# Column sums and diagonals in blocks of 92 tokens in place of 46

### Which function is being tuned?

```python
    s = jnp.einsum('bhtd,bhsd->bhts', qc, kc) * jnp.exp(dm - m_t[..., None])
    ...
    den = jnp.sum(s, axis=-1) + inter * jnp.einsum('bhtd,bhd->bht', qc, n)
    h = num / jnp.maximum(jnp.abs(den), jnp.exp(-m_t))[..., None]
...
    h = jax.nn.sigmoid(o.astype(f32)).reshape(B, T, H, Dh) * h.transpose(0, 2, 1, 3)
    h = h * lax.rsqrt(jnp.mean(h * h, axis=-1, keepdims=True) + EPS)
```

### What does the change do?

The window's 368 tokens are 8 blocks of 46 (two grid rows of 23). The denominators' and norms' sums, the masks' exponentials `em_t`, and both scaled identities now go by 4 blocks of 92. The selection matrix `msel` gets a block of zeros on either side, and each pair of 46-token products for the exponentials accumulates into one block of 92 partitions.

```diff
+TWO = 2 * DIAG
+NB = NCX // 2
...
-        msel = const("msel", [P, DIAG])
+        msel = const("msel", [P, 3 * DIAG])
...
-        r_den = r("r_den", [DIAG, 2, NCX, DIAG])
-
-        r_rms = r("r_rms", [DIAG, NCX, DIAG])
+        r_den = r("r_den", [TWO, 2, NB, TWO])
+
+        r_rms = r("r_rms", [TWO, NB, TWO])
...
                 for j in range(NCX):
-                    ins = pe.matmul(pair[0:DIAG, 1, j * 2 * HEADS:(j + 1) * 2 * HEADS], msel[:], cols[:, 2, NCC + j, :],
-                                    start=True, stop=True)
+                    b, second = divmod(j, 2)
+                    at_ = DIAG * (1 - second)
+                    ins = pe.matmul(pair[0:TWO, 1, b * 2 * HEADS:(b + 1) * 2 * HEADS], msel[:, at_:at_ + TWO],
+                                    cols[:, 2, NCC + j, :], start=(second == 0), stop=(second == 1))
...
-                    for j in range(NCX):
+                    for j in range(NB):
                         for d in range(2):
-                            ins = pe.matmul(dst[0:DIAG, 4 * j + 2 * d:4 * j + 2 * d + 2], p_sum[:, d, j * DIAG:(j + 1) * DIAG],
+                            ins = pe.matmul(dst[0:TWO, 4 * j + 2 * d:4 * j + 2 * d + 2], p_sum[:, d, j * TWO:(j + 1) * TWO],
                                             ones[:, 0:2], start=True, stop=True)
...
-                    ins = pe.matmul(dst[:, 0:NW], ones[0:DIAG, :], flat(r_den[:, job[2]]), start=True, stop=True)
+                    ins = pe.matmul(dst[:, 0:NW], ones[0:TWO, :], flat(r_den[:, job[2]]), start=True, stop=True)
...
-                    for j in range(NCX):
-                        ins = pe.matmul(dst[0:DIAG, 2 * j:2 * j + 2], h2[:, 0, j * DIAG:(j + 1) * DIAG], ones[:, 0:2],
+                    for j in range(NB):
+                        ins = pe.matmul(dst[0:TWO, 2 * j:2 * j + 2], h2[:, 0, j * TWO:(j + 1) * TWO], ones[:, 0:2],
                                         start=True, stop=True)
...
-                    ins = pe.matmul(dst[:, 0:NW], ones[0:DIAG, :], flat(r_rms[:]), start=True, stop=True)
+                    ins = pe.matmul(dst[:, 0:NW], ones[0:TWO, :], flat(r_rms[:]), start=True, stop=True)
...
-                    dve.tensor_tensor(r_den[:], own_column.unsqueeze(1).unsqueeze(1).to_broadcast([DIAG, 2, NCX, DIAG]),
-                                      den_t[:].rearrange("p c d -> p d c").unsqueeze(3).to_broadcast([DIAG, 2, NCX, DIAG]),
+                    dve.tensor_tensor(r_den[:], own_column.unsqueeze(1).unsqueeze(1).to_broadcast([TWO, 2, NB, TWO]),
+                                      den_t[:].rearrange("p c d -> p d c").unsqueeze(3).to_broadcast([TWO, 2, NB, TWO]),
                                       ALU.mult).then_inc(ring_of(job).out(job), 1)
...
     msel = np.where((s == t) & np.tile(inside, ROWS_CH)[None, :], 1.0, 0.0)
+    msel = np.concatenate([0 * msel, msel, 0 * msel], axis=1)
```

More of the change, by code:

```diff
@@ L332, in program @@
         dn = r("dn", [P, 2, NW])
-        em_t = r("em_t", [DIAG, NCX, 2 * HEADS])
-        den_t = r("den_t", [DIAG, NCX, 2])
-        rms_t = r("rms_t", [DIAG, NCX])
+        em_t = r("em_t", [TWO, NB, 2 * HEADS])
+        den_t = r("den_t", [TWO, NB, 2])
+        rms_t = r("rms_t", [TWO, NB])
         r = Region(KV, KV + 4 * size([P, D]))
@@ L1057, in gate_rows @@
                 for j in range(NCX):
-                    pe.matmul(pair[0:2 * HEADS, 0, j * DIAG:(j + 1) * DIAG], cols[:, 1, NCC + j, :], msel[:], start=True,
-                              stop=True)
+                    pe.matmul(pair[0:2 * HEADS, 0, j * DIAG:(j + 1) * DIAG], cols[:, 1, NCC + j, :], msel[:, DIAG:TWO],
+                              start=True, stop=True)
                 for j in range(NCX):
-                    ins = pe.matmul(pair[0:DIAG, 1, j * 2 * HEADS:(j + 1) * 2 * HEADS], msel[:], cols[:, 2, NCC + j, :],
-                                    start=True, stop=True)
+                    b, second = divmod(j, 2)
+                    at_ = DIAG * (1 - second)
+                    ins = pe.matmul(pair[0:TWO, 1, b * 2 * HEADS:(b + 1) * 2 * HEADS], msel[:, at_:at_ + TWO],
+                                    cols[:, 2, NCC + j, :], start=(second == 0), stop=(second == 1))
                 ins.then_inc(RA.done, 1)
@@ L1521, in _ @@
                     pair = RA.wait(act, job)
-                    act.activation(em_t[:].rearrange("p c r -> p (c r)"), pair[0:DIAG, 1, 0:NCX * 2 * HEADS], ACT.Exp, scale=-1.0
+                    act.activation(em_t[:].rearrange("p c r -> p (c r)"), pair[0:TWO, 1, 0:NB * 2 * HEADS], ACT.Exp, scale=-1.0
                                    ).then_inc(em_set, 1)
@@ L1624, in between @@
                     dst = ring_of(job).wait(act, job)
-                    act.activation(rms_t[:], dst[0:DIAG, 0:2 * NCX:2], ACT.Sqrt, scale=1.0 / DH, bias=eps[0:DIAG]
+                    act.activation(rms_t[:], dst[0:TWO, 0:2 * NB:2], ACT.Sqrt, scale=1.0 / DH, bias=eps[0:TWO]
                                    ).then_inc(ring_of(job).out(job), 1)
@@ L2045, in q_conv_of @@
                 last.then_inc(q_conv, 1)
-            own_column = ident[0:DIAG, 0:DIAG]
+            own_column = ident[0:TWO, 0:TWO]
             def diagonals(h):
@@ L2067, in between @@
                     floor = em_t[:].rearrange("p c (d h) -> p c d h", h=HEADS)[:, :, :, h - 1]
-                    den = dst[0:DIAG, 0:4 * NCX:2].rearrange("p (c d) -> p c d", d=2)
+                    den = dst[0:TWO, 0:4 * NB:2].rearrange("p (c d) -> p c d", d=2)
                     dve.scalar_tensor_tensor(den_t[:], den, -1.0, floor, ALU.mult, ALU.max)
@@ L2100, in between @@
                     dve.drain()
-                    dve.tensor_tensor(r_rms[:], own_column.unsqueeze(1).to_broadcast([DIAG, NCX, DIAG]),
-                                      rms_t[:].unsqueeze(2).to_broadcast([DIAG, NCX, DIAG]), ALU.mult).then_inc(rms_set, 1)
+                    dve.tensor_tensor(r_rms[:], own_column.unsqueeze(1).to_broadcast([TWO, NB, TWO]),
+                                      rms_t[:].unsqueeze(2).to_broadcast([TWO, NB, TWO]), ALU.mult).then_inc(rms_set, 1)
                     job = ("rms", h - 1)
```

### Where does the old version spend its time?

How to read it: one execution, slowest core, us unless ns; L and a number is a source line. 1 busy time by engine, 2 the same in 40 slices (tenths; PEclk the granted TensorE clock), 3 DMA queues, 4 the chain that set the end, 5 groups by cost and what they waited for, 6 DMA issues and landing times.

```text
span 901.8 us, 13450 instructions; the slowest of 8 cores (889.8 to 901.8 us)
## 1 busy us (share of the span) xinstructions
PE 843.7 (94%) x4970; PEld 721.2 (80%) x4970; DVE 423.7 (47%) x539; ACT 320.1 (35%) x485; POOL 291.8 (32%) x182
## 2 busy tenths in 40 slices
PE   4998999999897999798999999999998999899996
PEld 3426899899897998698997796787785899799872
DVE  4729758821330114732151266367459455596002
ACT  6826231253031222433437164273375132220001
POOL 1522111304323440324555527429329345200000
PEclk9998999999897999999999999999999999989998
DMA  8965154216713122542466235035142446999930
GB/s 271 322 209 124 47 146 183 55 66 165 166 37 107 42 73 91 167 166 70 119 192 224 94 94 187 24 113 168 48 129 101 163 143 201 320 343 308 293 140 23
DMA packets 44936, 133.82 MB, mean 148 GB/s; under 512 B 11992, under 2 KB 15832, under 8 KB 43592
## 3 DMA queue, kind: packets, MB, share of 16 engines
q1 hardware_dynamic: 35656, 126.93, 44.3%
q10 hardware_dynamic: 9216, 6.03, 2.5%
HBM read 119.25 MB, written 13.70 MB: 147 GB/s over the span
## 4 chain that ended last, share of the span: by engine, by line
PE 65%; DVE 9%; DMA 7%; POOL 6%; issue 3%; ACT 3%; DVEq 3%; POOLq 2%; ACTq 1%; SPq 0%
PE ps L870 14%; PE ps L871 13%; PE ps L872 13%; PE ps L1265 7%; POOL w_lo L497 4%; PE ps L1174 4%; PE ps L895 3%; PE ps L1295 3%; PE ps L1181 2%; DMA hw_scratch<-wt_lo 2%; DMA w_raw<-in_tiles 2%; POOLq L858 2%; PE ps L1278 2%; DMA ada<-in_ada_w 1%; DVE k_t L1880 1%
## 5 line engine op out<-in xcount | busy, mean ns | idle before, releaser
L497 POOL TENSOR_TENSOR w_lo<-w_raw,w_hi 128x1024 fp32r<-128x1024 f32 x70 | 176.2, 2522 | 293.4 <-ACT w_hi L1320 289.7
L870 PE MATMUL ps<-w_hi,h_hi 128*128 128x256 f32 x320 | 94.0, 294 | 2.6 <-DVE w_t L1935 2.6
L871 PE MATMUL ps<-w_lo,h_hi 128*128 128x256 f32 x320 | 93.5, 292 | 0.0
L872 PE MATMUL ps<-w_hi,h_lo 128*128 128x256 f32 x320 | 93.5, 292 | 0.0
L870 PE MATMUL ps<-hw,w_hi 128*128 128x368 f32 (+1 forms) x256 | 87.8, 343 | 0.0
L1320 ACT ACTIVATE w_hi<-w_raw 128x1024 fp32r<-128x1024 f32 x70 | 73.1, 1053 | 40.3 <-DMA w_raw<-in_tiles 38.2
L871 PE MATMUL ps<-hw,w_hi 128*128 128x368 f32 (+1 forms) x256 | 86.4, 337 | 0.0
L872 PE MATMUL ps<-hw,w_lo 128*128 128x368 f32 (+1 forms) x256 | 86.2, 337 | 0.0
L870 PE MATMUL ps<-h_hi,w_hi 128*128 128x512 f32 (+1 forms) x216 | 77.7, 360 | 4.5 <-DVE h_lo L1797 4.5
L1174 PE MATMUL ps<-p_buf,v_tok 128*128 128x368 f32 (+7 forms) x320 | 74.4, 377 | 5.8 <-DVEq L2132 5.4
L1174 PEld LDWEIGHTS ps<-p_buf,v_tok 128*128 128x128 f32 x320 | 53.5, 190 | 30.1 <-issue 12.1
(11 more groups left out here) (291 smaller groups left out, 1676.2 us busy)
## 6 DMA issues: line engine op xcount, KB each, us to landing
w_raw<-in_tiles SPq DMA_DIRECT2D x74, 512.0 KB, 4.2
w_two<-in_tiles SPq DMA_DIRECT2D x28, 1024.0 KB, 6.4
ada<-in_ada_w SPq DMA_DIRECT2D x32, 512.0 KB, 4.8
ada_buf<-in_ada_w SPq DMA_DIRECT2D x16, 512.0 KB, 16.2
x_raw<-in_x_tok SPq DMA_DIRECT2D x8, 512.0 KB, 15.8
hw<-hw_scratch SPq DMA_DIRECT2D x2, 1600.0 KB, 9.4
st_scratch<-st ACTq DMA_DIRECT2D x14, 192.0 KB, 7.5
kt_scratch<-k_t SPq DMA_DIRECT2D x2, 1280.0 KB, 9.9
```

Source lines behind the costliest of these rows:

```text
L497: return eng.tensor_tensor(w_lo[s][:], w_raw[s][:], w_hi[s][:].bitcast(F32), ALU.subtract).then_inc(w_low, 1)
L870: pe.matmul(dst, ah, bh, start=start, stop=False)
L871: pe.matmul(dst, ah, bl, start=False, stop=False)
L872: return pe.matmul(dst, al, bh, start=False, stop=stop)
```

### How long did it take before?

| what | before |
|---|---|
| time, median of 3 runs | 907.46 us |
| the three runs | 904.9, 907.46, 936.7 us |
| the profiled execution, time | 903.77 us |
| its span, slowest core | 901.8 us |
| its mean granted TensorE clock, slowest core | 0.968 |
| TensorE busy | 843.7 us, 94% |
| VectorE / ScalarE / GpSimd busy | 423.7 / 320.1 / 291.8 us |
| TensorE's share of the chain that ended last | 65% |

### What did the forecast say?

The prediction took TensorE as the path between two heads. From 907.5 us it took 0.8 us off, up to 0.5 on and some 0.2 off in small steps, to about 907; it forecast 906.9 us, range 904 to 910.

### Did it help?

Run time went down by 0.86%.

The changed kernel takes 899.17 us (median of 14 runs) where the kernel before takes 907.02 us (median of 14). The ratio is 0.9914 with a 95% interval of 0.989 to 0.9938: between 5.6 and 10.0 us less. In some executions the cores of one die or of both ran at a lower granted clock and took longer; they count in the medians and are left out of the ratios.

A forecast was written before the change was run, and what follows sets the result against it.

The forecast's parts named there:

- twice the contracted rows should leave their 1.43 us alone: Products spreading the results back between heads: 368 columns move as before, so their time stays 1.43 us.
- the halved number of sums: Column-of-ones products between heads: half as many, wider; denominators 1.48 to 1.38 us, norms 0.78 to 0.69.
- The pace therefore follows the stationary width almost in proportion: Short products on TensorE: 46 ns (denominators) or 49 ns (norms) at 46 wide, 118 ns at 128 wide.
- The estimate of 86 ns at 92: Each column-of-ones product at 92 wide: 86 ns, taken between 46 and 118 ns.
- 0.10 + 0.09 us a head: Time freed on TensorE in the denominators' and norms' sums between two heads, 0.8 us over four heads.
- The products for the masks' exponentials: Masks' products on TensorE: still 16 records but wider, 0.86 us becomes 1.4 us.
- the chain soon goes to GpSimd's split of a weight: Behind the masks' products: GpSimd's split takes 2.86 us, so at most part of 0.5 us reaches the end.
- VectorE's scaled diagonals: On VectorE: 736 elements stay in each partition, so their 917 ns stays.
- the strongest way to the other side: 92-wide loads at 118 ns: denominators 1.89 us, norms 0.94, masks' 1.9; about 911 us. Slower overall had chance 0.015.

### Why was the prediction wrong?

The forecast was 906.9 us, 904 to 910; the time was 899.17 us, 7.85 us less than the 907.02 us before, by interval 5.6 to 10.0.

**The main cause.** The gain is not that of half as many products. Before the change four kinds of groups between two heads used at most half of TensorE's array: the sums of denominators and norms had 46 stationary columns, the products that spread the results contracted 46 rows. Each lost time where it met the full-size projection products on either side, and there the trace shows the next weights' load starting together with its product and not ahead of it. I call this an edge. At 92 these edges are gone. With the spreading products alone contracted over 92 rows (46 of them zeros, no product fewer) the kernel took 0.9956 of its time, interval 0.9931 to 0.998, and 4.0 us less on the stretch from the first scores to the last head's spread of the norms. With 68 stationary columns and 92 rows and every product kept it took 0.994 (0.9915 to 0.9965). The whole change takes 6.06 us off that stretch.

**Where the 6.06 us went.** With the spreads alone 4.0 us go. Of these about 2.8 us are the edges of the spreads, about 0.4 us for a head's denominators and as much for its norms (at the last head for the denominators alone), about 1.0 us is the clock's (see below), and 0.2 us were not traced. The other 2.0 us come with the wider sums: about 0.25 us of edges for each of two groups a head, and 0.12 us a head for halving the number; at the last head, where these products wait for VectorE and ScalarE, less of it counts. The 6.06 us are a mean over eight cores of one execution each; the 1.8 us between them and the median difference lie inside the interval and were not traced further.

**The step that failed.** The prediction said of the spreading products that "twice the contracted rows should leave their 1.43 us alone". They took 1.24 us, and with the time around them 0.39 us less. The four records' own pace, 0.31 us each, is indeed unchanged; the 1.43 us already held an edge of 0.19 us, and more stood in the product behind it. Both could be read before the change, in the chain of waits. There four products of scores, 368 columns too, take 1.24 us (L1181), and the first product behind the spread 0.38 us where its neighbour has 0.18:

```profile
506.18 1.24 PE ps L1181 x4
...
523.65 0.38 PE ps L870
524.03 0.18 PE ps L871
```

So the sum put at nothing what these products lost and could get back, and the same holds of the edges around the short sums and of the clock.

**The sums.** The prediction took the gain from the halved number of sums alone. "The pace therefore follows the stationary width almost in proportion" held: a record took 43 ns at 46 columns, 58 at 64, 62 at 68, 82 at 92, 112 at 128. The estimate of 86 ns at 92 was 4 ns too high. The Trainium skill, in TensorE: Matmul & The Clock Gate, section LDWEIGHTS, has a load at its columns divided by 1.2, in ns; worked out from that, an estimate for these widths is 38, 53, 57, 77 and 107. The trace agrees but for 5 ns more at each width. So the term "0.10 + 0.09 us a head" was right in kind and somewhat too large for the halving alone (0.12 us), and it left out the edges of these groups: the denominators took 0.33 us less from one projection product to another, the norms' sums 0.30.

**The threshold.** With the number of products held, 64 columns cost 0.25 us more around the group than 68, though the loads are shorter. The Trainium skill says in TensorEngine Tiling (Array Packing), Tiling Modes, Key Properties, that changing the tiling mode drains TensorE, and its list there, Available Configurations, has column sizes of 128, 64 and 32 and the same for rows. If groups of up to 64 columns or rows run in a smaller mode, they change the mode twice by that rule and those of 68 or 92 don't; the trace agrees, at 0.25 us for a group narrow in columns and 0.39 us for one narrow in rows. That the gap is such a drain, no run here shows; what the runs show is the gap, its size and that 68 columns are free of it. For rows they show it at 46, a group of 64 rows that the change left alone still has it in both kernels, and 92 are free of it; between 64 and 92 rows nothing was measured.

**The clock.** The prediction had no term for it. In the kernel before, the granted clock fell from 2.4 to 1.2 GHz on 5 of 8 cores at the third head, where the norms' spread with its two edges is followed directly by 16 products of two moving columns. The part from that spread to the next scores took 6.29 us on the profiled core and 4.73 us on the cores where the clock held. With the norms' spread alone over 92 rows it fell there on none. Of the mean over the cores this is 0.84 us (5.57 against 4.73); on two cores a fall reached into the next scores, and five falls of 1.55 us on eight cores come to about 1.0 us of the gain, an estimate. Why the clock falls behind some of these groups stays open. At the last head, after 710 us, it fell in both kernels, on 7 cores before and 6 after.

**The other steps.** The products for the masks' exponentials, which kept their number and went from 46 to 92 columns, grew as said, from 0.86 to 1.47 us in the timeline. The reason why little of it should reach the end, that the chain soon goes to GpSimd's split of a weight, did not hold in the profile after: there the chain runs through these products (1.40 us) and on along TensorE. How much of it the kernel pays is not shown. VectorE's scaled diagonals stayed at 0.92 us. That a 92-wide load costs as much as a 128-wide one, the strongest way to the other side, did not happen: 82 against 112 ns.

### What carries over to other kernels?

Look at the gap ahead of and behind a group of small products, not only at its records: if the first product behind it is longer than its neighbours and the group's first weight load doesn't start ahead, the group pays an edge of 0.1 to 0.2 us on each side, however short it is. Here 68 columns in place of 64 took it away, and 92 rows in place of 46; padding with zero rows or unread columns is enough. A column costs about 0.83 ns in each record, rows cost nothing that could be seen. Where several short groups stand in a row, count also what they do to the clock.

### What was not expected of the hardware?

- The edge goes between 64 and 68 stationary columns: a gap of 0.27 us ahead of the group becomes 0.19, at the same number of products.
- Contracting 92 rows in place of 46, half of them zeros, makes the four records of the denominators' spread, with the time around them, 0.39 us shorter.
- Blocks of 64 and 28 columns in turn take 354 ns for four records, about 150 ns more than their loads.
- The granted clock fell though TensorE showed no idle time there: behind 32 records of 64 stationary and two moving columns (1.96 us) on some cores, and behind 64 and 28 columns in turn (2.83 us) on all. Behind 32 of 68 columns (1.94 us) it fell at the first three heads on none of 16 cores in two kernels; at the last head, where the engine had waited shortly before, on one. One fall costs about 1.55 us.
